# Stores of turned keys and queries issued by ScalarE instead of SyncE, in a streaming encoder layer

## The edit

SP no longer begins the stores of `kqT`; its `kvq` loop loses that block and the three steps behind the last event that were there for it. ScalarE, behind its two copies of a turned tile, waits for them to be done and begins the same stores itself: one for a key tile, three for a query tile. Destinations, sizes and semaphores stay the same.

```diff
@@ SP, kvq
-                for s in range(len(evs) + 4):
+                for s in range(len(evs) + 1):
...
-                    if 0 <= s - 3 < len(evs):
-                        sec, i, m = evs[s - 3]
-                        q0, r = tl[i]
-                        if sec != "v":
-                            sp.wait_ge(kqT_ok, 2 * (kq0 + m + 1))
-                            src = kqT[:, m % 2, :, 0:r].bitcast(F32)
-                        if sec == "k":
-                            dst = k_d[:, :, t0 + q0:t0 + q0 + r] if i < 4 else ks_d[:, :, PAST:PAST + DEC]
-                            sp.dma_start(dst.rearrange("h p k -> p h k"), src).then_inc(kq_st[m % 2], 16)
-                        elif sec == "q":
-                            dst = q_d[:, :, :, t0 + q0:t0 + q0 + r]
-                            sp.dma_start(dst[:, :, 0, :].rearrange("h p k -> p h k"), src).then_inc(kq_st[m % 2], 16)
-                            for p0 in (0, HD):
-                                sp.dma_start(dst[:, HD - p0:P - p0, 1, :].rearrange("h p k -> p h k"),
-                                             src[p0:p0 + HD]).then_inc(kq_st[m % 2], 16)
@@ ScalarE, kvq
                                 nc.scalar.copy(kqT[:, m % 2, 4 * q:4 * q + 4, 0:r],
                                                ps[:, q, 0:4 * r].rearrange("p (a b) -> p a b", a=4)).then_inc(kqT_ok, 1)
+                            act.wait_ge(kqT_ok, 2 * (kq0 + m + 1))
+                            t0 = c * CHUNK
+                            src = kqT[:, m % 2, :, 0:r].bitcast(F32)
+                            if sec == "k":
+                                dst = k_d[:, :, t0 + q0:t0 + q0 + r] if i < 4 else ks_d[:, :, PAST:PAST + DEC]
+                                act.dma_start(dst.rearrange("h p k -> p h k"), src).then_inc(kq_st[m % 2], 16)
+                            else:
+                                dst = q_d[:, :, :, t0 + q0:t0 + q0 + r]
+                                act.dma_start(dst[:, :, 0, :].rearrange("h p k -> p h k"), src).then_inc(kq_st[m % 2], 16)
+                                for p0 in (0, HD):
+                                    act.dma_start(dst[:, HD - p0:P - p0, 1, :].rearrange("h p k -> p h k"),
+                                                  src[p0:p0 + HD]).then_inc(kq_st[m % 2], 16)
```

## The program it belongs to

```python
proj = rmsnorm(x, g_mix) @ w_in            # a | gate | q | k | v, 512 columns each
a, gate, q, k, v = split(proj)
u = a * sigmoid(gate)                      # group A: causal conv of width 31, LayerNorm, silu, w_pw
c = silu(layernorm(dwconv31(past_conv ++ u) + b_dw)) @ w_pw
q = rmsnorm(q.reshape(t, 8, 64), g_q)      # group B: 8 heads of 64
k = rmsnorm(k.reshape(t, 8, 64), g_k)
o = stick_breaking_attention(q, past_k ++ k, past_v ++ v)      # keys before the query only
x = x + concat(c, o) @ w_out
x = x + relu(rmsnorm(x, g_ff) @ w_ff1) ** 2 @ w_ff2
return x, k, v, u[-30:]                    # of both streams
```

## Where the time went without the edit

| | |
|---|---|
| median of three runs | 3188.62 us (3188.24 to 3200.39) |
| the profiled execution's own time | 3192.35 us |
| its span | 3190.6 us |
| TensorE matmuls busy | 2825.5 us, 89% |
| VectorE busy | 1708.2 us, 54% |
| ScalarE busy | 1015.8 us, 32% |
| GpSimd busy | 750.8 us, 24% |
| mean transfer rate | 193 GB/s, all on one queue |

### Its profile

The page is one execution under the profiler, slowest core; times in us unless marked ns, Lnnn a source line. Parts: engine busy times, 40 slices in busy tenths (PEclk is TensorE's granted clock), DMA queues, the critical chain, the costliest instruction groups (busy, mean ns, idle before and its releaser), DMA issues. The chain is left out here.

```text
span 3190.6 us, 37314 instructions
## 1 busy us (share of the span) xinstructions
PE 2825.5 (89%) x13936; PEld 2317.2 (73%) x13936; DVE 1708.2 (54%) x2630; ACT 1015.8 (32%) x2030; POOL 750.8 (24%) x622
## 2 busy tenths in 40 slices
PE   6845599688999979899999979899999989999999
PEld 5624477467777867678888868677778767788887
DVE  4865446654655436646667436753778752322222
ACT  3234312333454221224544221222555530201010
POOL 4443102524455201102222002200333320000000
PEclk9966699799999999899999999999999999999999
DMA  8584445746667655745554553674444446434342
GB/s 302 197 278 134 139 175 179 272 175 252 219 236 253 255 214 198 264 172 202 205 180 166 201 218 138 207 260 174 150 156 165 137 152 230 158 136 182 127 190 83
DMA packets 262288, 616.72 MB, mean 193 GB/s; under 512 B 23330, under 2 KB 159522, under 8 KB 213982
## 3 DMA queue, kind: packets, MB, share of 16 engines
q1 hardware_dynamic: 262109, 614.32, 54.1%
HBM read 445.32 MB, written 168.94 MB: 193 GB/s over the span
## 5 line engine op out<-in xcount | busy, mean ns | idle before, releaser
L878 POOL TENSOR_TENSOR beta<-beta,stay 128x512 f32<-128x512 f32 (+3 forms) x328 | 325.5, 994 | 729.3 <-DVE stay L1400 729.3
L1534 PE MATMUL ps<-h2T_hi,w_s 128*128 128x512 f32 (+1 forms) x1280 | 474.8, 371 | 15.5 <-ACT kqT L1036 13.9
L1777 PE MATMUL ps<-w_s,hid_hi 128*128 128x512 f32 (+1 forms) x1088 | 441.9, 406 | 36.9 <-DVE hid_lo L1474 36.8
L1535 PE MATMUL ps<-h2T_lo,w_s 128*128 128x512 f32 (+1 forms) x1280 | 463.1, 362 | 0.0
L1536 PE MATMUL ps<-h2T_hi,w_s 128*128 128x512 f32 (+1 forms) x1280 | 463.0, 362 | 0.0
L1778 PE MATMUL ps<-w_s,hid_lo 128*128 128x512 f32 (+1 forms) x1088 | 430.4, 396 | 0.0
L1779 PE MATMUL ps<-w_s,hid_hi 128*128 128x512 f32 (+1 forms) x1088 | 430.2, 395 | 0.0
L1261 DVE SCALAR_TENSOR_TENSOR cacc<-uT,vecs,cacc 128x512 f32<-128x512 f32 (+1 forms) x480 | 389.0, 866 | 2.0
L1469 DVE TENSOR_TENSOR resid<-ps,resid 128x512 f32<-128x512 f32 x256 | 176.1, 688 | 310.8 <-PE ps L1779 310.0
L1095 ACT ACTIVATE stay<-ps 128x512 f32<-128x512 f32 (+3 forms) x328 | 173.4, 529 | 473.7 <-DVE ps L1388 234.5
L818 POOL TENSOR_TENSOR w_s<-w_raw,w_s 128x1024 fp32r<-128x1024 f32 x94 | 238.2, 2553 | 319.4 <-ACT w_s L929 319.3
(11 more groups left out here) (148 smaller groups left out, 4852.9 us busy)
## 6 DMA issues: line engine op xcount, KB each, us to landing
w_s<-w_scratch SPq DMA_DIRECT2D x282, 1024.0 KB, 7.2
w_scratch<-w_s SPq DMA_DIRECT2D x94, 1024.0 KB, 6.8
w_raw<-in_w_ff SPq DMA_DIRECT2D x64, 512.0 KB, 5.3
a_k<-k_scratch SPq DMA_DIRECT2D x80, 256.0 KB, 4.0
a_v<-v_scratch SPq DMA_DIRECT2D x80, 256.0 KB, 3.7
a_q<-q_scratch SPq DMA_DIRECT2D x64, 256.0 KB, 4.1
w_raw<-in_w_in SPq DMA_DIRECT2D x20, 512.0 KB, 7.8
q_scratch<-kqT SPq DMA_DIRECT2D x33, 256.0 KB, 4.8
```

The costliest lines, as they stand in the source:

```text
L878: nc.gpsimd.tensor_tensor(v[0:q.r, 0:n], v[0:q.r, 0:n], stay[q.z % 3][0:q.r, 1:n + 1], ALU.mult).then_inc(s_a, 1)
L1534: nc.tensor.matmul(out, w[0], x[0], start=start, stop=False)
L1535: nc.tensor.matmul(out, w[0], x[1], start=False, stop=False)
L1777: nc.tensor.matmul(o, hid_hi[x][:, k, q0:q0 + r], wh[:, c0:c0 + BANK], start=k == 0, stop=False)
```

## Expected

TensorE, busy 89%, was taken to lose time only where it waits, as for the last kqT copy. Terms 0 - 6 + 5.4 + 5.7 = +5.1 us on 3192.35 gave 3197.5, on the median 3194; range 3178 to 3208, own range 3188 to 3199.

## Timing with the edit

Change in run time: +0.43%.

The changed kernel took 3204.74 us (median of 6), the kernel before 3190.72 us beside it: ratio 1.0043, 95% interval 1.0027 to 1.0060. It is slower by 14 us. That is less than the 0.5% that the prediction called "within", though the interval reaches beyond it. The two profiled executions differ by 12.1 us of span.

The account below looks back on a forecast made before the run.

Parts of the forecast that it names:

- rival C: ScalarE held in its issue of m4 over 4.3 us, delaying later copies in chunks 1 to 3: +17 us, 3206; chance 0.17.
- chunk 0: Earlier LayerNorm squares, up to 6 us, cancel against VectorE taps slowed 6 us by splits: sum 0, bounds -6 and +3.
- chunk 1: First-use f2 loads go out early into idle engines, so the first Relu comes earlier: -6 us, range -4.6 to -8.5.
- chunk 2: At the end of kvq, early f2 loads collide with query stores; m5's landing delays the last copy: +5.4 us.
- chunk 3: Same collision of early loads with query stores at the end of kvq, delaying the last copy: +5.7 us.
- all the rest: Every other wait taken as unchanged, k and v phases above all: 0 us.
- TensorE's waits for the last copy are the place: End of each kvq: ScalarE's last kqT copy hangs on a landing, and TensorE waits for it, 4.8 us at the longest.
- Key tiles' issues cost nothing: On ScalarE a key tile's store costs 0.37 us, 17 times, 6.3 us, covered by waits for the next product.
- m4's issue, 2.3 us, fits the slack of 4.35: ScalarE issues m4's stores in 2.3 us, covered by the last tile's cast, which waited 4.35 us for VectorE.
- Rival A: Stores on their own queue served side by side with loads; chunks 2 and 3 cost 0.7 us each: -4.6 us, 3184; chance 0.18.
- Rival B: Chunk 1's gain of 6 us taken back by a later wait in that window: +11.1 us, 3200; chance 0.15.
- An own queue gains at most 0.4 us: m7's copy cannot start before ScalarE has issued m6's stores; an earlier landing wins at most 0.4 us a chunk.

Follow-up runs that it names:

- e7: Kernel before, stores on SP, chunk 1's four f2 loads early, each chunk's last query tile copied into the vpack buffer: 3174.7 us beside 3194.0, 0.9941.
- e3: Kernel before, all stores on SP, but in chunk 1 SP begins the four f2 loads ahead of the query tiles' stores: ratio 0.9982.
- e5: Changed kernel, but key tiles' stores stay on SP at their old place; only query tiles' stores on ScalarE: ratio 1.0027.
- e4: Kernel before, all stores on SP, but in every chunk SP begins the next four loads ahead of the last four query tiles' stores: ratio 1.0021.
- e8: Changed kernel with each chunk's last query tile copied into the vpack buffer, also the source of its stores: ratio 1.0051.
- e2: Changed kernel, but in chunks 2 and 3 SP waits at the end of kvq for ScalarE's last kqT copy: level with e1.
- e6: As e5, and in chunks 2 and 3 SP holds the next loads until the last query tiles' stores have landed: ratio 0.9998 to the kernel before.
- e1: Changed kernel, but in every chunk SP waits at the end of kvq for ScalarE's last kqT copy: 1.9 us above the kernel before.

## Review

### Why the prediction came out as it did

The forecast was 3194 us with a range of 3178 to 3208. The measured ratio on its own base is 3188.62 x 1.0043 = 3202 us: inside the range, 8 us from the forecast, and outside the forecast's own range of 3188 to 3199. The range held because it was wide enough for rival C's 3206, and C's price was not what was paid, so that the number fell inside is in part luck. By two signs that the prediction itself had named, its forecast was wrong: m4's issue lasted over 4.3 us, and another place moved by more than 2 us. The rows of the table, against the sum of the prediction:

```
                      forecast   measured
chunk 0                  0         -0.6
chunk 1                 -6         -4.5
chunk 2                 +5.4       +4.9
chunk 3                 +5.7       +8.9
all the rest             0         +3.4
sum                     +5.1      +12.1
```

Step by step:

- *TensorE's waits for the last copy are the place.* Shown: e7 took them away and won about 14 us beyond the early loads of e3.
- *Key tiles' issues cost nothing.* The issues themselves took 0.37 to 0.43 us each. But the step missed that the queue changes for them too: beside the value stores they made ScalarE's casts wait 12 us more, and about 2.6 us of it reached TensorE in chunk 3 (8.9 - 6.3, changed kernel and e5). The prediction's closing words took every other wait in the k and v phases as unchanged. That is the step that failed.
- *m4's issue, 2.3 us, fits the slack of 4.35.* This failed too. It took 0.37 + 6.18 = 6.55 us from 1313.36 on. The size was taken from an idle queue, while the loads were being predicted to be in it. That was rival C's mechanism, but it came without most of C's price of 4 us on top of the collision: in the row of chunk 2, e4, with no issue on ScalarE, lost 4.0 us, the changed kernel 4.9 and e5 6.3.
- *Chunk 2, +5.4 us, by a later landing of m5.* The size was right: +4.9 to +6.3 (changed kernel, e5), and e4's +4.0 shows the same without a second queue. The wait was not the one named: the last copy was held by ScalarE's own issue of m6 (3.71 us of "issue"), and the waits for a landing grew by 2.7 us in the whole run where 5 to 6 in each of two chunks were to show. Rival A, stores served side by side at no cost, is refuted: the share was 1.00 from 1316 on and the loss came.
- *Chunk 3, +5.7 us.* Measured +8.9, of which the collision alone is about 6.3 (e5) and the key stores about 2.6. The term was mis-sized by the second part.
- *Chunk 1, -6 us.* Measured -4.5 in the row of `window(0)`, -5.5 with SP alone (e3). The Relu came 5.4 us earlier, inside the 4.6 to 6.5 given, but the key stores took part of the gain: at 720 us the changed kernel had won 2.6 us since 555, and e3 and e5 5.8 each. The up to 2 us for a smaller overlap with the splits did not come: 7.10 instead of 7.58 us. Rival B, the gain lost later in that window, is refuted: the row runs to the window's end, and e3 still has -5.5 there.
- *Chunk 0, 0.* Measured -0.6, by the two effects that were to cancel. e3, unchanged in chunk 0, has +1.6 in this row, so it tells no more than that neither bound was reached.
- *An own queue gains at most 0.4 us.* Nowhere did the changed kernel gain at a copy; e8 shows that ScalarE's own issue bounds it.

The Trainium skill's sentence (DMA: Bandwidth & Descriptors, "Issuing engines are not separate DMA queues") that transfers from several issuers interleave on the same engines agrees with these runs: from 1316 to 1332 us the engines' share was 1.00 and 1.04 with two queues and 0.97 and 1.08 with one (e4), with nearly the same loss. The other half of what the Trainium skill says there, that a second issuer saves the sequencer's time, holds for SP, and it is this saving that let the loads collide. The Trainium skill's rule on a DMA instruction's lock (Perfetto Trace Analysis, "DMA Instruction — HWDGE (DVE, Sync)") alone would have cost m4 0.5 us; the two stores took 4.3 us longer than on an idle queue, and did so on SP in e4 too, where no other engine was issuing.

**The other rows: the clock.** Between 1799 and 1933 us, where no edit lies, six of the nine traces lose 2.4 to 3.2 us and e3, e5 and e7 nothing. The granted clock over these same products, each trace cut at the same matmuls, orders them: 0.92 to 0.93 in the six, 0.95 in e3, e5, e7 and the kernel before, all of them behind a wait of 11 to 12 us for `xin`. Over those of 1126 to 1150 us it was 0.79 in the kernel before and e5 and 0.73 or 0.74 in the others, which took 1.1 to 2.2 us more. The steps of 1.5 to 1.6 us are the same thing. Over the products of 516 to 524 us the granted clock was 0.75 or 0.76 in the kernel before, e2, e6 and e8 and 1.00 in the others, which took 1.5 to 1.6 us less. Over those of 1258 to 1268 us it was 0.85 in e2, e3, e4 and e6 and 1.00 in the others, and those four are 1.5 to 1.6 us longer. Over those of 2008 to 2020 us it was 0.86 in the kernel before, e3, e5 and e7 and 1.00 in the others, which are 1.5 us shorter. In each of these TensorE ran at the lower of its two levels for a while in one trace and not in another. What stays open is whether an edit brought such a stretch about; e3, whose edit is in chunk 1 alone, has one at 1258 us. With one trace a kernel, a row is good only to about 3 us where one lies in it.

### What to carry to other kernels

When an engine that issues transfers waits, ask what its wait was holding back: a wait removed there sends the next large loads into whatever short store another engine is waiting for. Move the loads ahead only where the transfer engines are idle before the awaited store, and hold them behind it elsewhere. Before moving a store to the engine that makes the data, count the issue at its length under load (here 6 to 12 us for the 2 us of an idle queue), since everything behind it in that engine's program waits, and count the queue order that is lost with it.

### What the hardware showed that was not expected

The issue of two 256 KB stores in pieces of about 500 bytes (7437 packets for 3.73 MB on the second queue) took 1.88 us on idle transfer engines, 6.18 to 7.27 us with four 1 MB loads in flight, on ScalarE as on SP, and 7.48 and 7.92 us when it began together with such loads (e1, e2). The two 128 KB stores of the tile of 64 frames, begun together with loads, took 10.44 and 11.58 us (e1, e2).

Four of GpSimd's 128x1024 splits took 9.26 us while VectorE was idle and 14.07 us beside VectorE's taps. A tap took 0.74 us without splits beside it; beside them (chunk 0 and the four taps of `window(0)`) a tap took either the same 0.74 or 2.71 to 2.97 us, four times as long.
